# Differential attention: GpSimd's splits wait for the map's weight, the sums of squares are taken in two tiles, and constants are multiplied while the stage opens

### What does this kernel compute?

```python
def diff_attention(q, k, v, lam):
    scale = HEAD_DIM ** -0.5
    def block(j, qb):
        logits = jnp.einsum("bqhmd,bkhmd->bhmqk", qb, k).astype(jnp.float32) * scale
        p = jax.nn.softmax(logits, axis=-1)
        a = (p[:, :, 0] - lam * p[:, :, 1]).astype(v.dtype)
        return jnp.einsum("bhqk,bkhd->bqhd", a, v)
    return map_query_blocks(block, q)
...
def finish(o, n):
    return (rms_norm_2(o, subln_g) * (1.0 - lambda_init)).reshape(b, n, MIX_WIDTH_2)
```

### What does the change do?

Four things. GpSimd's splits of the next group's queries and keys wait, beside the high part, for the semaphore `weight_known` to reach `y`. The sum `far` is taken one loop turn of VectorE later than `near`, instead of right behind it. TensorE multiplies constants into PSUM bank 7 behind the scores of the first three tiles, four times 256 columns each. And `first_rows`, in all four layers, multiplies constants five times instead of three.

```diff
                             if n == min(1, last - 1):
                                 pool.wait_ge(queries_high, g)
+                                if y:
+                                    pool.wait_ge(weight_known, y)
                                 operands.q_low_plain(g % 2, p, q_cols).then_inc(queries_low, 1)
                             if n == min(2, last - 1):
                                 pool.wait_ge(keys_high, g)
+                                if y:
+                                    pool.wait_ge(weight_known, y)
                                 operands.k_low(g % 2, p, k_cols).then_inc(keys_low, 1)
...
                         operands.scores(pe, lambda hd: W.scores(M, x, hd), g % 2, g % 2, m * P // 2, keys
                                         ).then_inc(scored, 1)
+                        if x < 3:
+                            keep_running(pe, M, 4, 7)
...
-                for x in range(X + 7):
+                for x in range(X + 8):
...
-                    if x - 6 in ends:
-                        g = ends.index(x - 6)
-                        dve.wait_ge(squared, 2 * g + 2)
-                        for dst, src in ((near, clamped[:, g % 2]), (far, scaled)):
+                    for lag, dst in ((6, near), (7, far)):
+                        if x - lag in ends:
+                            g = ends.index(x - lag)
+                            dve.wait_ge(squared, 2 * g + 2)
+                            src = clamped[:, g % 2] if lag == 6 else scaled
                             nc.vector.tensor_reduce(dst[:, W.start[g]:ends[g]],
                                                     src[:, 0:width(g)].rearrange("p (t n) -> p t n", n=P), AX_X,
                                                     ALU.add).then_inc(reduced, 1)
...
             def _(pe):
-                keep_running(pe, M, 3, 0)
+                keep_running(pe, M, 5, 0)
```

### What did one profiled run look like?

One profiled execution on the slowest core, in us unless ns is written; L12 is line 12 of the kernel. 1 busy time (PEld: TensorE's weight loads), 2 busy tenths in 40 slices (PEclk: granted clock), 3 DMA queues, 4 the chain that ended last, 5 costly groups with the idle time before them and its releaser, 6 DMA issues. The chain is left out here.

```text
span 3465.5 us, 52212 instructions
## 1 busy us (share of the span) xinstructions
PE 3223.5 (93%) x20824; PEld 2623.2 (76%) x20824; DVE 1503.8 (43%) x2673; ACT 1341.1 (39%) x2457; POOL 1143.7 (33%) x628
## 2 busy tenths in 40 slices
PE   7988999999989999989999999978999987799999
PEld 6856788777667887888787888767878766688687
DVE  4973443117744432132376310257323348733373
ACT  3352333223433332243366312257232236724463
POOL 3531444345414443424101322233234311225202
PEclk9999999999989999989999999999999999899999
DMA  4344222223442222212000111110112200013102
GB/s 142 113 168 168 81 96 92 88 86 119 166 175 79 93 96 88 97 59 89 26 2 20 55 56 61 55 41 14 49 62 85 80 20 1 1 50 105 47 2 74
DMA packets 80664, 260.00 MB, mean 75 GB/s; under 512 B 11808, under 2 KB 13600, under 8 KB 80416
## 3 DMA queue, kind: packets, MB, share of 16 engines
q1 hardware_dynamic: 80416, 256.58, 22.2%
HBM read 239.24 MB, written 2.10 MB: 70 GB/s over the span
## 5 line engine op out<-in xcount | busy, mean ns | idle before, releaser
L166 PE MATMUL ps<-hs,head 128*128 128x512 f32 x4176 | 882.3, 368 | 18.2 <-PEq L86 5.9
L166 PE MATMUL ps<-hs,WS 128*128 128x512 f32 x4176 | 869.3, 366 | 5.5 <-POOL WS L147 5.5
L166 PEld LDWEIGHTS ps<-hs,head 128*128 128x128 f32 x4176 | 717.1, 190 | 176.3 <-issue 19.4
L166 PEld LDWEIGHTS ps<-hs,WS 128*128 128x128 f32 x4176 | 714.2, 189 | 149.1 <-issue 9.1
L147 POOL TENSOR_TENSOR WS<-W,WS 128x1024 fp32r<-128x1024 f32 x168 | 408.7, 2433 | 637.9 <-ACT WS L139 637.9
L147 POOL TENSOR_TENSOR head<-W,head 128x1024 fp32r<-128x1024 f32 x165 | 399.1, 2419 | 653.0 <-ACT head L139 653.0
L139 ACT CAST WS<-W 128x1024 fp32r<-128x1024 f32 x168 | 175.9, 1047 | 360.0 <-PE ps L166 330.0
L1571 ACT ACTIVATE prob<-ps,low 128x768 f32<-128x768 f32 (+4 forms) x320 | 223.2, 699 | 192.2 <-DVE low L1643 189.9
L1104 PE MATMUL ps<-kk,qq 64*128 64x256 f32 (+3 forms) x2064 | 221.3, 342 | 71.9 <-ACT prob L1308 34.7
L1104 PEld LDWEIGHTS ps<-kk,qq 64*128 64x128 f32 x2064 | 163.8, 192 | 140.1 <-issue 73.9
L139 ACT CAST head<-W 128x1024 fp32r<-128x1024 f32 x165 | 172.8, 1047 | 214.6 <-PE ps L166 211.2
(11 more groups left out here) (283 smaller groups left out, 3924.7 us busy)
## 6 DMA issues: line engine op xcount, KB each, us to landing
W<-in_stream_dram SPq DMA_DIRECT2D x432, 512.0 KB, 3.5
swap<-prj SPq DMA_DIRECT2D x168, 64.0 KB, 2.4
band<-in_bias_band_dram SPq DMA_DIRECT2D x8, 512.0 KB, 3.4
prj<-prj SPq DMA_DIRECT2D x64, 64.0 KB, 3.0
xT<-in_x_dram SPq DMA_DIRECT2D x4, 512.0 KB, 8.4
W<-in_stream_dram SPq DMA_DIRECT2D x1, 2048.0 KB, 13.4
out_dram<-xT SPq DMA_DIRECT2D x8, 256.0 KB, 2.7
xT<-in_ctx_dram SPq DMA_DIRECT2D x1, 1024.0 KB, 6.0
```

The source lines that it names most:

```text
L166: last = pe.matmul(out, a(i), b(j), start=start and n == 0, stop=stop and n == 2)
```

### How fast was the old version?

| what | value |
|---|---|
| median of 3 runs | 3480.87 us (3474.05 to 3481.51) |
| profiled execution | 3467.25 us; span 3465.5 us |
| mean granted TensorE clock | 0.966 |
| TensorE matmul busy | 3223.5 us (93%) |
| VectorE / ScalarE / GpSimd busy | 1503.8 (43%) / 1341.1 (39%) / 1143.7 us (33%) |
| first scores and last weight of the stage that the change acts on | 2825.94 and 3014.5 us of the span |
| granted clock from 2826 to 2840 us / from 2840 to 2860 us | 0.51 / 1.00 |
| TensorE, VectorE busy, 2860 to 2880 us | 16.13 and 17.26 of 20 us |
| weights (L1345) of over 1.5 us | five, at 2877.24, 2896.04, 2915.53, 2934.34, 2954.02 us |

### What was expected?

It took a wide tile as bound by a ring of scores, two maxima on VectorE, two exponentials, next scores. Gains of 8, 2 and 1 to 2 us, less 1 us, made minus 11 us: 3470 us, 3463 to 3479 eight times in ten.

### What happened to the run time?

New time over old: 0.9955, so close to no change.

The changed kernel took 3457.31 us (median of 5 runs, 3453.69 to 3464.71), beside 3474.05 us for the kernel before in as many runs (3468.64 to 3481.51): a ratio of 0.9955, interval 0.9936 to 0.9974. Timed again later, it took 3456.82 us beside 3474.54 us (18 runs of the kernel before), ratio 0.9957 (0.9943 to 0.9970). That is about 15 us less, 10 to 20. The prediction was 3470 us, with a range that ended at 3463.

A forecast was written before the change was run, and what follows sets the result against it.

The forecast's parts named there:

- The weight meets GpSimd's split, and moving the sum ends it: 8 us: Wide tiles, differential stage: with far later, the weight ends before GpSimd's key split starts; five times, 8 us gained.
- The margin of 0.15 us: Weight forecast to end near 2876.87, split to start at 2877.02; if this failed, the meetings would stay.
- The added waits decide nothing: GpSimd's split: the added wait on weight_known asks for the tile before's weight, already made; no gain from it.
- Shorter gaps keep the clock up: 1 to 2 us: TensorE after the opening: shorter idle gaps keep its clock up later, 1 to 2 us gained.
- Constants at the opening: 2 us: TensorE, stage opening: four constant products, 2.04 us at full clock, fit the 2.96 us gap; 2 us gained.
- The narrow tiles lose 1 us: Narrow tiles: ScalarE's next square may wait for the later far sum, 1 us lost.
- The time, 3470 us: Whole program: minus 11 us, giving 3470 us; faster by over 0.2% given a chance of 0.70.

### Why was the prediction right about the cause and wrong about the time?

The main cause is the later second sum of squares: VectorE makes the weight of five tiles before GpSimd's split begins, in 0.22 us each in place of 1.60. With that alone on the old kernel the program took 3462.33 us beside 3474.54 (ratio 0.9965, 0.9952 to 0.9977), and the stretch with five late tiles shrank from 96.08 to 85.79 us. With everything but that, the stretch took 96.00 us.

- *The weight meets GpSimd's split, and moving the sum ends it: 8 us.* Right. Five weights of 1.60 us became 0.22 us; the next maxima came 4.27 us after the last ones instead of 5.91, so 1.64 us for each of the five, 8.2 us. The margin of 0.15 us ahead of the split held in all five; the longest weight left is one of 0.69 us. The forecast put 7.5 us of long weights into five meetings; 6.9 us lay there, and the rest in three weights of 0.43 to 0.46 us among the tiles of 256 keys. That the meeting, not the late place, makes the weight long was shown by a kernel that kept both sums together and let the split wait for the tile's own weight: 0.22 us again, and 11.5 us less in all (ratio 0.9967).

- *Why they meet.* A scale-and-multiply over one column each (128x1) stayed for 1.60 us until GpSimd's 1.81 us subtraction had ended, while a reciprocal (0.16 us) and the maxima (1.82 us, unchanged) passed beside that same subtraction. With the split delayed, the roles turned: VectorE's 1.01 us combination, begun 0.06 us earlier, stretched GpSimd's clamp from 0.61 to 1.43 us. The Trainium skill, "SBUF — State Buffer", section "Who interferes with whom", says that a VectorE instruction with two inputs in SBUF contends with a GpSimd instruction that reads SBUF, and that the order of issue decides which of two is blocked. The trace agrees: the weight (1.60 us) reads `inv` and `total`, the reciprocal (0.16 us) reads one input, and of the two that met the one begun later was the long one both times.

- *The added waits decide nothing.* Right. With waits and constants but both sums together, the split still started before the weight, and five weights of 1.6 us stayed. The wait asks for the weight of the tile before.

- *Shorter gaps keep the clock up: 1 to 2 us.* Right in kind, a little small: the stretch lost 10.3 us, of which 8.2 are the five maxima; the other 2 lie where the clock fell before (0.91 to 0.98 in the four stretches from 2900 to 2980 us, 1.00 after). That was behind three of the five late tiles, where the next two tiles together took 9.34, 9.51 and 9.35 us; after the change they took 8.63 to 8.69.

- *Constants at the opening: 2 us.* The size held only as a mean: 22.8 us for the opening in four traces with them, 24.9 in four without. The step to it, that they run at full clock in the gap between the scores, did not hold: the first constants took 3.78 us at a granted clock of 0.50 in one trace of the changed kernel, where they pushed the second scores back, and 2.51 in the other; 2.04 had been counted. Five products for three in the short stage gave nothing that shows: the first scores took 2.29 us behind them all the same.

- *The narrow tiles lose 1 us.* Wrong, with little at stake: a stretch over them took 37.63 us before, 37.31 and 36.81 after, and 37.91 with the later sum alone.

- *The time, 3470 us.* This is the step that failed. The sum started from 3480.87 us, the median of three runs that spread over 7.5 us, and took it as known; with 23 runs the old kernel's median is 3475.06. The 11 us taken from that gives 3464 us, at the lower end of the range that was given. The range of 3463 to 3479 allowed for little of this. So some 6 of the 12.7 us between 3470 and the measured 3457.31 are the base; the rest is the gain, 11 us forecast and about 15 measured. Why it was larger is open in part: the traces show about 12 us in the stage (10.3 in the middle, 2.1 at the opening), the two timings of the changed kernel 15 us with intervals of 9 to 22 and 10 to 20. The later sum alone gave 12 us and the rest of the change 3.5 (none to 7), which add up to the 15; whether the few us over the 12 are spread or a gain elsewhere, the runs do not settle.

### What carries over to other kernels?

A tiny instruction on VectorE can last nearly as long as a large one on GpSimd that it meets (1.60 beside 1.81 us here): look for a group whose median and maximum differ sevenfold (219 and 1610 ns here), and for the GpSimd instruction that ends with it. Then move it by what precedes it on its own engine, or by a wait on its own result, not on the result before. And take the time before from as many runs as its spread asks for: here the base was off by some 6 us, half of the 11 us that were forecast.

### What did the runs show of the hardware that was not expected?

The clock fell behind gaps shorter than the 2.96 us that the constants were meant for. TensorE in the kernel before, behind the late tile at 2896 us:

```profile
2900.56 1.54 PE L1104 MATMUL ps<-kk,qq 64*128 64x512 f32 x12 [2.51 <-ACT prob L1308]
2902.03 1.54 PE L1277 MATMUL ps<-const,prob 128*128 128x128 f32 x6
2903.37 2.23 PE L1289 MATMUL ps<-vtok,probT 128*128 128x128 f32 x12
2905.53 1.32 PE L1104 MATMUL ps<-kk,qq 64*128 64x512 f32 x12
2906.78 0.88 PE L1277 MATMUL ps<-const,prob 128*128 128x128 f32 x6
2907.49 1.50 PE L1289 MATMUL ps<-vtok,probT 128*128 128x128 f32 x12
```

After 2.51 us of idle the scores take 1.54 us, the turns 1.54 where the next tile's take 0.88, the products 2.23 where they take 1.50. The granted clock is 1.00 up to 2900.5 us, 0.64 from there to 2904, 0.85 to 2907 and 1.00 again. Of the five gaps behind late weights, all of 2.50 to 2.52 us, three did this; behind the other two, as at 2881.76 us, the scores took 1.31 us, and the runs do not show why. So a delay of 1.6 us on VectorE cost more on TensorE, in three tiles of five: behind the late weight at 2934.34 us two further weights start 5.23 us apart, where ordinary ones start 4.29 us apart.
